# The samples' layer spread over the prompt's steps, in a two-input transformer layer on 8 cores

## The edit

The samples' separate pass behind step 7 is gone. Their projections run in step 0, each behind the last prompt group that reads the same weight block, with the block still in its slot; their retention runs in the late part ahead of step 0. Each of the eight late parts turns one chunk of cached keys as before, but then takes the samples' scores, exponentials and value products with that chunk at once (four heads side by side in column groups) and adds them up in SBUF; the chunk's values are loaded to SBUF in the same part. The output projection, feed-forward and down projection of the samples' 64 rows run in step 7 behind the prompt's, on the same weight blocks. The copies KTs and VSs in DRAM are gone. The diff, cut:

```diff
+S_BEHIND = {7: F5, 11: 1, 19: 0, 27: 2, 31: 4, 39: 6, 43: 3}
+S_STAGES = {3: (0, 0), 5: (0, 1), 7: (0, 2), 9: (0, 3), 12: (1, 0), 14: (1, 1), 16: (1, 2), 18: (1, 3)}
+S_HEADS = {13: 1, 22: 0, 33: 4}
...
+            last = (("w used", key),) if x == X_LAST[key[2]] and (i > 0 or x not in S_BEHIND) else ()
...
+    def pe_sample_group(self, pe, w, cb):
+
...
+        key, cb = ("Wi", 0, cb), 5 if cb == F5 else cb
+        W = self.w_view(self.place[key])
+        w.wait_ge(*m.at("hT", "S"))
+        w.wait_ge(*self.freed(7, ("drained", "S", cb)))
+        for g in range(4 if cb == 6 else 1):
+            for k in range(8):
+                if cb == 6:
+                    mm = pe.matmul(ps[:, 7, g * 64:(g + 1) * 64], lhsT=W[:, k, g * 128:(g + 1) * 128], rhs=self.hS[:, k, :], start=k == 0, stop=k == 7)
+                else:
+                    mm = pe.matmul(ps[0:64, 7, :], lhsT=self.hS[:, k, :], rhs=W[:, k, :], start=k == 0, stop=k == 7)
+        mm.then_inc(*m.inc("pe_proj", ("acc", "S", cb), ("w used", key)))
...
+    def pe_sample_retention(self, pe, w, q, stage):
+
...
+        if stage == 0:
+            w.wait_ge(*m.at("headT", "S", 4))
+            w.wait_ge(*m.at("headT", "S", 3))
+            w.wait_ge(*self.freed(6, ("U drained", ("s", q))))
+            for h in range(4):
+                mm = pe.matmul(ps[rows, 6, h * 32:(h + 1) * 32], lhsT=self.keTS[:, h, rows], rhs=self.qdS[:, h, rows], start=True, stop=True)
+            mm.then_inc(*m.inc("pe_ret", ("sret qk", q)))
+        elif stage == 1:
+            w.wait_ge(*m.at("shb", q))
+            w.wait_ge(*m.at("sret scores", q))
+            w.wait_ge(*m.at("drained", "S", 5))
+            for h in range(4):
+                cut, out = slice(h * 128, (h + 1) * 128), ps[:, 6, 128 + h * 32:160 + h * 32]
+                pe.matmul(out, lhsT=self.SbS[:, cut], rhs=self.qdS[:, h, rows], start=True, stop=False)
+                mm = pe.matmul(out, lhsT=self.vRS[rows, cut], rhs=self.PmS[rows, h * 32:(h + 1) * 32], start=False, stop=True)
+            mm.then_inc(*m.inc("pe_ret", ("sret o", q)))
+        elif stage == 2:
+            w.wait_ge(*m.at("sret sq", q))
+            pe.matmul(ps[:, 6, 256:384], lhsT=self.onesf[:, :], rhs=self.et[:, 0, 0:128], start=True, stop=True).then_inc(*m.inc("pe_ret", ("sret ss", q)))
+        else:
+            w.wait_ge(*m.at("sret scaled", q))
+            for h in range(4):
+                cut = slice(h * 128, (h + 1) * 128)
+                mm = pe.matmul(ps[:, 6, cut], lhsT=self.keS[rows, cut], rhs=self.vRS[rows, cut], start=True, stop=True)
+            mm.then_inc(*m.inc("pe_state", ("U", ("s", q))))
 
...
+    def pe_chunk(self, pe, w, c, k):
...
+        m, ps, psT = self.m, self.ps, self.psT
+        q, u = c // 4, c % 4
+        rows = slice(32 * q, 32 * q + 32)
+        if k in (3, 5):
+            p, bank = k // 5, 3 - k // 5
+            w.wait_ge(*m.at("chunk k", c))
+            w.wait_ge(*self.freed(bank, ("chunk kT", c, p)))
+            for half in range(2):
+                h = 2 * p + half
+                for kt in range(4):
+                    t = pe.transpose(psT[:, bank, half * 512 + kt * 128:half * 512 + (kt + 1) * 128], self.vst[:, kt, h * 128:(h + 1) * 128], self.identb[:, :])
+            t.then_inc(*m.inc("pe_transposed", ("chunk pair", c, p)))
+        elif k in (10, 14):
+            a = (k - 10) // 4
+            half = slice(64 * a, 64 * a + 64)
+            w.wait_ge(*m.at("chunk kT", c, 1))
+            w.wait_ge(*m.at("headT", "S", 0))
+            w.wait_ge(*self.freed(3, ("chunk exp", c, a)))
+            for h in range(4):
+                mm = pe.matmul(ps[32 * h:32 * h + 32, 3, :], lhsT=self.qS[half, h, rows], rhs=self.kst[half, h, :], start=True, stop=True)
+            mm.then_inc(*m.inc("pe_chunk", ("chunk qk", c, a)))
+        elif k == 18:
+            w.wait_ge(*m.at("chunk exp", c, 1))
+            w.wait_ge(*self.freed(3, ("chunk PT", c)))
+            for a in range(2):
+                for kt in range(4):
+                    t = pe.transpose(psT[:, 3, (4 * a + kt) * 128:(4 * a + kt + 1) * 128], self.vst[:, a, kt * 128:(kt + 1) * 128], self.identb[:, :])
+            t.then_inc(*m.inc("pe_chunk", ("chunk P turned", c)))
+        elif k == 19 and u == 3:
+            w.wait_ge(*m.at("headT", "S", 1))
+            w.wait_ge(*self.freed(3, ("self exp", q)))
+            for a in range(2):
+                half = slice(64 * a, 64 * a + 64)
+                for h in range(4):
+                    mm = pe.matmul(ps[32 * h:32 * h + 32, 3, 32 * a:32 * a + 32], lhsT=self.qS[half, h, rows], rhs=self.kS[half, h, rows], start=True, stop=True)
+                mm.then_inc(*m.inc("pe_chunk", ("self qk", q, a)))
+                w.wait_ge(*m.at("self qk", q, a))
+        elif k == 20 and u == 3:
+            w.wait_ge(*m.at("self exp", q))
+            w.wait_ge(*m.at("self zero", q))
+            w.wait_ge(*self.freed(3, ("self PT", q)))
+            for a in range(2):
+                t = pe.transpose(psT[0:64, 3, 128 * a:128 * a + 128], self.vst[:, 0, 64 * a:64 * a + 64], self.identb[:, :])
+            t.then_inc(*m.inc("pe_chunk", ("self P turned", q)))
+        elif k == 22:
+            w.wait_ge(*m.at("chunk PT", c))
+            w.wait_ge(*m.at("chunk v", c))
+            w.wait_ge(*self.freed(2, ("chunk acc", c)))
+            if u == 3:
+                w.wait_ge(*m.at("self PT", q))
+                w.wait_ge(*m.at("vS"))
+            for a in range(2):
+                for kt in range(4):
+                    for h in range(4):
+                        mm = pe.matmul(ps[32 * h:32 * h + 32, 2, 128 * a:128 * a + 128], lhsT=self.turned(a, kt, h), rhs=self.tokb[:, kt, h * 128:(h + 1) * 128],
+                                       start=kt == 0, stop=kt == 3 and u < 3)
+                if u == 3:
+                    for h in range(4):
+                        mm = pe.matmul(ps[32 * h:32 * h + 32, 2, 128 * a:128 * a + 128], lhsT=self.vst[0:64, 1, 128 * a + 32 * h:128 * a + 32 * h + 32],
+                                       rhs=self.vS[:, h * 128:(h + 1) * 128], start=False, stop=True)
+            mm.then_inc(*m.inc("pe_chunk", ("chunk V", c)))
+
+    def turned(self, a, kt, h):
+
+        at = (4 * a + kt) * 128 + 32 * h
+        return self.vst[:, 2 + at // 512, at % 512:at % 512 + 32]
...
     def pe_sample_out(self, pe, w):
+
+        m, ps = self.m, self.ps
         for c2 in range(2):
-            self.pe_out_part(pe, w, "S", c2, 0, 4 + c2, (4, 5, 6, 7, 0, 1, 2, 3), 64)
+            key = ("Wo", NS - 1, c2)
+            W = self.w_view(self.place[key])
+            for q in range(2):
+                w.wait_ge(*m.at("oS", q))
+                w.wait_ge(*m.at("sret out", q))
+            w.wait_ge(*self.freed(c2, ("o gated", "S", c2)))
+            for k in range(8):
+                mm = pe.matmul(ps[0:64, c2, :], lhsT=self.oS[:, k, :], rhs=W[:, k, :], start=k == 0, stop=k == 7)
+            mm.then_inc(*m.inc("pe_proj", ("o acc", "S", c2), ("w used", key)))
...
+        mm.then_inc(*m.inc("pe_ff", ("ff u", st, j), *(last if i < NS - 1 else ())))
+        if i == NS - 1:
+            w.wait_ge(*m.at("hT", "NS"))
+            w.wait_ge(*self.freed(j % 2, ("ffT", "S", j)))
+            for part in range(2):
+                for k in range(8):
+                    mm = pe.matmul(ps[:, j % 2, 64 * part:64 * part + 64], lhsT=W[:, k, 256 * part + fc * 128:256 * part + (fc + 1) * 128], rhs=self.hNS[:, k, :],
+                                   start=k == 0, stop=k == 7)
+            mm.then_inc(*m.inc("pe_ff", ("ff", "S", j), *last))
...
+        last = (("w used", key),) if s == 3 else ()
+        mine = done + (last if i < NS - 1 else ())
+        if mine:
+            mm.then_inc(*m.inc("pe_ff", *mine))
+        if i == NS - 1 and s == 3:
+            if bi == 0:
+                w.wait_ge(*self.freed(2 + half, ("y gated", "S", half)))
+            for kk in range(k0, k1):
+                w.wait_ge(*m.at("ffT", "S", kk))
+                mm = pe.matmul(ps[0:64, 2 + half, :], lhsT=self.ffS[:, kk, :], rhs=W[:, kk - k0, :], start=kk == 0, stop=kk == NKF - 1)
+            mm.then_inc(*m.inc("pe_ff", *((("y acc", "S", half),) if bi == 2 else ()), *last))
...
     def tensor_program(self, pe, w):
...
             self.pe_group(pe, w, 0, x)
+            if x == 3:
+                self.pe_sample_hT(pe, w, "S", self.xnS, 7)
+            if x in S_BEHIND:
+                self.pe_sample_group(pe, w, S_BEHIND[x])
+            if x in S_HEADS:
+                self.pe_sample_heads(pe, w, S_HEADS[x])
             if x == 11:
                 self.pe_bias_tables(pe, w)
         for k in range(N_SEG):
             self.pe_late(pe, w, -1, k)
             if k % 3 == 2:
                 self.pe_ada(pe, w, k // 3)
...
+            if k in S_STAGES:
+                self.pe_sample_retention(pe, w, *S_STAGES[k])
         for i in range(NS):
...
-        for p in range(4):
```

(107 more changed lines are left out.)

711 lines of the change are left out of this document (339 added, 372 removed).

## What the kernel has to compute

```python
h = rms_norm(x, g_norm1) * (1.0 + scale1) + shift1
z = jnp.einsum('bld,de->ble', h, w_in)
qa, ka, va, qr, kr, vr, gr = jnp.split(z, SPLITS, axis=-1)
...
if k_hist is None:
    oa = diff_attention_blocked(qa, ka, va, pos, rel_bias, lam, g_subln, lam_init)
    ...
    S_new, orr = retention_scan(S0, qr, kr, vr, log_gamma)
else:
    k_all = jnp.concatenate([k_hist.astype(ka.dtype), ka], axis=1)
    v_all = jnp.concatenate([v_hist.astype(va.dtype), va], axis=1)
    ...
    oa = diff_attention(qa, k_all, v_all, pos, k_pos, rel_bias, lam, g_subln, lam_init)
    S_new, orr = retention_chunk(s_hist.astype(jnp.float32), qr, kr, vr, log_gamma)
orr = rms_unit(orr).astype(x.dtype).reshape(B, L, H_R * DV_R) * jax.nn.silu(gr)
o = jnp.concatenate([oa.reshape(B, L, H_A * DV_A), orr], axis=-1)
x = x + gate1 * jnp.einsum('ble,ed->bld', o, w_out)
h2 = rms_norm(x, g_norm2) * (1.0 + scale2) + shift2
ff = jax.nn.silu(jnp.einsum('bld,df->blf', h2, w_ff_gate)) * jnp.einsum('bld,df->blf', h2, w_ff_up)
x = x + gate2 * jnp.einsum('blf,fd->bld', ff, w_ff_down)
```

## Where the time went without the edit

| | us |
|---|---|
| Time, median of 3 runs | 4080.89 (3803.17 to 4220.28) |
| Profiled execution, its time | 3804.61 |
| Profiled execution, span of the slowest core | 3803.1 |
| TensorE busy with matmuls | 3249.3 (85%) |
| ScalarE busy | 1915.1 (50%) |
| VectorE busy | 1706.2 (45%) |
| GpSimd busy | 349.5 (9%) |
| The chain that ended last: TensorE, DMA, ScalarE, VectorE | 69%, 10%, 8%, 7% |

### Its profile

How to read it: one execution, slowest core, us unless ns; L and a number is a source line. 1 busy time by engine, 2 the same in 40 slices (tenths; PEclk the granted TensorE clock), 3 DMA queues, 4 the chain that set the end, 5 groups by cost and what they waited for, 6 DMA issues and landing times.

```text
span 3803.1 us, 59615 instructions; the slowest of 8 cores (3775.9 to 3803.1 us)
## 1 busy us (share of the span) xinstructions
PE 3249.3 (85%) x19678; PEld 1374.0 (36%) x19678; DVE 1706.2 (45%) x2978; ACT 1915.1 (50%) x2979; POOL 349.5 (9%) x547
## 2 busy tenths in 40 slices
PE   4867676789988999989999989999999999998745
PEld 3333233334433443344333433334333342223334
DVE  2524332454455445643565346643465435663121
ACT  3244312653375237732775267762777617992142
POOL 1310131001000100010011000100011000000000
PEclk9968888999999999999999999999999999999856
DMA  8867899425442544344434453335434243223426
GB/s 156 147 126 159 173 181 214 150 84 159 157 156 80 146 163 156 95 127 179 154 101 115 144 198 98 104 102 185 154 99 115 72 172 107 63 62 122 166 87 233
DMA packets 248273, 519.10 MB, mean 136 GB/s; under 512 B 38809, under 2 KB 185440, under 8 KB 220456
## 3 DMA queue, kind: packets, MB, share of 16 engines
q1 hardware_dynamic: 129658, 329.93, 26.0%
q0 software_dynamic: 118320, 185.37, 21.8%
HBM read 489.22 MB, written 87.30 MB: 152 GB/s over the span
## 4 chain that ended last, share of the span: by engine, by line
PE 69%; DMA 10%; ACT 8%; DVE 7%; issue 6%; POOL 0%; DVEq 0%; ACTq 0%; POOLq 0%; SPq 0%
PE psall L788 12%; PE psall L931 12%; PE psall L914 8%; PE psall L1120 8%; PE psall L1124 8%; PE psall L1141 6%; PE psall L1087 3%; PE psall L966 3%; DMA s_wring<-wu 3%; ACT s_ffT L1573 2%; DMA s_ktb<-KT 2%; PE psall L976 2%; PE psall L786 1%; DMA s_wring<-w_ada 1%; PE psall L743 1%
## 5 line engine op out<-in xcount | busy, mean ns | idle before, releaser
L1573 ACT ACTIVATE s_ffT<-psall 128x1024 bf16<-128x1024 f32 (+3 forms) x1024 | 967.6, 988 | 305.0 <-PE psall L914 194.4
L931 PE MATMUL psall<-s_ffT,s_vsb 128*128 128x512 bf16 (+2 forms) x2304 | 681.8, 381 | 5.6 <-ACT s_ffT L1573 4.5
L914 PE MATMUL psall<-s_qT,s_ktb 64*128 64x512 bf16 (+2 forms) x2304 | 448.1, 381 | 94.8 <-ACT s_ffT L1573 53.4
L1120 PE MATMUL psall<-s_hN,s_wring 128*128 128x512 bf16 (+1 forms) x1584 | 360.1, 372 | 63.4 <-DMA s_wring<-wu 50.2
L2157 DVE TENSOR_TENSOR s_lg<-s_lg,s_ffT 128x1024 f32<-128x1024 f32 x296 | 363.9, 1229 | 109.1 <-ACT s_ffT L1573 99.8
L788 PE MATMUL psall<-s_wring,s_hO 128*128 128x512 bf16 x1536 | 372.4, 383 | 18.4 <-DVE s_lg L2188 9.1
L2196 DVE TENSOR_TENSOR s_ffT<-psall,s_lg 128x512 bf16<-128x512 f32 (+1 forms) x198 | 126.6, 640 | 540.9 <-PE psall L1124 508.6
L1597 ACT ACTIVATE s_lg<-psall 128x512 f32<-128x512 f32 (+1 forms) x198 | 110.0, 556 | 514.5 <-PE psall L1120 513.7
L1141 PE MATMUL psall<-s_wring,s_ffT 128*128 128x512 bf16 (+1 forms) x1452 | 348.8, 389 | 8.5 <-DMA s_wring<-wd 5.1
L1124 PE MATMUL psall<-s_hN,s_wring 128*128 128x512 bf16 (+1 forms) x1584 | 349.7, 366 | 0.0
L914 PEld LDWEIGHTS psall<-s_qT,s_ktb 64*128 64x128 bf16 x2304 | 117.6, 93 | 543.0 <-issue 541.7
(11 more groups left out here) (271 smaller groups left out, 3553.5 us busy)
## 6 DMA issues: line engine op xcount, KB each, us to landing
s_wring<-Wgu SPq DMA_DIRECT2D x88, 1024.0 KB, 5.5
s_wring<-Wi SPq DMA_DIRECT2D x55, 1024.0 KB, 6.1
s_ktb<-KT SPq DMA_DIRECT2D x288, 128.0 KB, 2.3
s_vsb<-VS SPq DMA_DIRECT2D x288, 128.0 KB, 2.1
s_wring<-Wd SPq DMA_DIRECT2D x32, 1024.0 KB, 5.9
s_rt<-rope POOLq DMA_DIRECT2D x88, 256.0 KB, 4.0
s_wring<-w_in POOLq DMA_DIRECT2D x16, 1024.0 KB, 18.5
s_xo<-xs POOLq DMA_DIRECT2D x32, 512.0 KB, 6.0
```

What stands on the lines that cost most here:

```text
L914: mm = pe.matmul(self.ps[:, b, c0:512], lhsT=self.ktb[half, n % KV, cut], rhs=self.qT[half, h, c0:512], start=True, stop=True)
L931: mm = pe.matmul(ps[:, 4 + k, c0:512], lhsT=self.vsb[:, n % KV, cut], rhs=self.P[:, g % RING, k, c0:512], start=first, stop=last)
L1120: mm = pe.matmul(ps[:, bg, 0:T], lhsT=W[:, k, fc * 128:(fc + 1) * 128], rhs=self.hN[:, k, 0:T], start=k == 0, stop=k == 7)
L1573: act.activation(out=self.P[:, g % RING, :, c0:512], in_=ps[:, b0:b0 + 2, c0:512], func=AF.Exp, scale=0.125, bias=bias).then_inc(*m.inc("a ...
```

## On the chip

Run time went down by 3.1%.

Over four timed executions the changed kernel took 3857.4 us in the median (3684.9 to 4069.8), the kernel before 3944.1 us (3803.2 to 4220.3). Their ratio is 0.9685, with a 95% interval of 0.9644 to 0.9727: faster by 3.1%.

What follows compares the result with a forecast made beforehand. It took the samples' separate tail as wholly on the path and TensorE as full in the prompt's segments that receive the work: 3803 - 221 + 32 + 31 + 20 = 3665, plus some 7 of stalls, 3672 us; 8 in 10 between 3640 and 3720.

Steps and rivals of the forecast that it cites:

- That the tail lies wholly on the path: Samples' pass behind the prompt's last residual: the change takes all 224 us off the end, less about 3, so -221 us.
- Step 7, +32 us: Samples' work in step 7: wide matmuls 13 us, gate and up about 11, transposes and longer residual and norm chain 8.
- Step 0, +20 us: Samples' projections in step 0: 48 wide matmuls, 10 us, plus round trips that hold weight slots longer; +20 us together.
- The cached chunks, 3.9 us each, +31 us: Eight cache chunks: each eight wide score matmuls, at most 1.7 us, and 40 transposes and narrow value matmuls, about 2.2 us.
- No term for the saved copies through memory: The forecast's sum counted no time for the removed copies of the samples' cache in DRAM.
- The way to be slower: In-order TensorE held by each chunk's 1 MB value load, 8 x 18.5 = 148 us, making 3820 us; slower given 0.02.
- stalls: Some 7 us added to the sum of 3665 us, making 3672 us.

## Looking back

### Why the prediction was right in its direction, and where it was off

The main cause of the gain is that the samples' separate pass behind the last step is gone. In the kernel before, 224 us of the slowest core lay behind the prompt's last residual, with TensorE busy about half of the time, for 100 us of it at a granted clock of 0.50. Leaving just that pass out of the kernel before took it from 3803.3 to 3585.8 us, 217.5 less; the prediction had 221. The same work inside the prompt's steps costs 98.4 us (3684.7 with it, 3586.3 without), so that 119 us are left as gain.

Two steps of the prediction failed. It charged the cached chunks with TensorE's matmuls alone, 31 us, and put what they do to the prompt's own attention parts at nothing; together that measured 60.7 us. And it took one span of 3803.1 us for the time of the kernel before, which put the median of the executions outside its range.

- **That the tail lies wholly on the path, 224 us less 3 for a store.** Right in its mechanism, as the 217.5 us show; the 3 us should have been 6, as that is what the kernel before still takes behind the samples' last residual (3797.1 to 3803.1). The work is cheaper inside the steps because it shares what is there: no weight block is loaded for the samples alone, its hand-overs lie behind the prompt's matmuls, and in step 7 it runs at the full clock. The samples' gate and up matmuls are an example: 0.43 us for eight in the tail, 13.9 / 44 = 0.32 us for eight inside, where the granted clock is 1.00. The busy times inside step 7 (columns as in the groups of lines):

```profile
L1189 PE MATMUL psall<-s_hO,s_wring 128*128 128x64 bf16 x352 | 13.9, 193 | 0.0
L1217 PE MATMUL psall<-s_wring,s_hO 128*64 128x512 bf16 x44 | 10.6, 382 | 0.0
L1150 PE MATMUL psall<-s_wring,s_oS 128*64 128x512 bf16 x16 | 3.6, 380 | 0.0
```

- **Step 7, +32 us.** Somewhat too high. The output, feed-forward and late part of step 7 grew by 3.5 + 9.8 + 9.3 = 22.6 us. The wide matmuls were sized well (10.6 + 3.6 = 14.2 us busy, 13 forecast); the 8 us for transposes and a longer norm chain were too much, as the output part, in which most of them lie, grew by 3.5 with the samples' 16 output matmuls in it.
- **Step 0, +20 us, of which half for round trips that hold weight slots.** Too high as well: that stretch became 18.6 us longer, but the samples' work there costs 14.6 (217.2 us with it, 202.6 without, both without the chunk work), and 3.6 belong to the first chunk. The projections' matmuls alone are 11.5 + 1.1 us busy, so about 2 us were lost to anything else, held slots included:

```profile
L824 PE MATMUL psall<-s_wring,s_ktb 128*64 128x512 bf16 x48 | 11.5, 382 | 0.0
...
L822 PE MATMUL psall<-s_ktb,s_wring 128*128 128x64 bf16 x32 | 1.1, 193 | 0.0
```

- **The cached chunks, 3.9 us each, +31 us.** This is the term that was wrong by most. With the samples' work on the cached chunks left out alone the kernel took 3624.0 us, so it costs 60.7, twice the term. The matmul time was even sized too high, 3.9 us against 2.0 measured in one late part: four score matmuls in four column groups took 0.40 us together, not 4 x 0.216. The Trainium skill, TensorEngine Tiling (Array Packing), Key Properties, says that different tiles of the array can execute matmuls in parallel; the 0.40 us agree. What was left out weighs more. The seven late parts between two steps, the down projections in which the chunk work lies, are 30.8 us longer by the chunk work, and only 15 us of that are its own matmuls; 9 us are added idle time, and 7 us are other matmuls that take longer, where the granted clock stood at 0.50 for 63.5 us instead of 44.1. And the attention parts, in which 0.1 us of its matmuls lie, lost 21 us in the mean of the cores by one profile of the changed kernel and 14 by another. There TensorE's waits for keys rose from 23.8 us to 36.4 and 31.6, and what in the chunk work brings that about stays open.
- **No term for the saved copies through memory.** Right for the time: without any of the samples' work the changed kernel, which has no copies, took 3586.3 us, and the kernel before without its separate pass, which still makes them, 3585.8. But the removed store of turned keys had a side effect that the prediction didn't see: in GpSimd's queue it had held the loads of the next input rows (4 x 512 KB) until 17 us into each attention. Without it they start at 4 us, among 4 MB of weights, and the key loads land later. With these loads held back again attention parts 1 to 5 fell from 954.5 to 942.8 us in the mean of the cores, and TensorE's waits for keys from 31.6 to 24.7. The time, 3648.1 us against 3658.7, is not clear of noise. The Trainium skill, DMA: Bandwidth & Descriptors, Issuing engines are not separate DMA queues, says that the DMAs of all engines run on the same 16 DMA engines and interleave. The traces agree: the key loads, issued by SyncE at the start of the attention, land after 9.1 us in the mean when GpSimd's loads are held, and after 11.2 when they are not.
- **The way to be slower, that values of a chunk hold TensorE 18.5 us each.** It did not happen: the values had landed at least 35 us before their first matmul, and no wait before it was for a load.
- **The time of 3672 us, range 3640 to 3720.** The median of the four executions, 3857.4 us, lies outside. The step that failed here is the base of the sum: it is one span of 3803.1 us, near the lowest of the times before (3803 to 4220 us, median 4081), and the range leaves no room for that spread, which the changed kernel has too (3685 to 4070). Against its two fastest executions, 3684.9 and 3686.0 us, the forecast was 13 us too low, and the terms add up to it: 98.4 us put back instead of 90 (the chunks 30 us over their term, step 0 and step 7 together 15 under, and 7 us had been set aside for stalls), and 217.5 us taken away instead of 221. That the sum came so near is in part luck: most of its largest miss, 30 us, was made up by the 15 us that two terms had too much and the 7 us for stalls.

### What to carry to other kernels

A small, latency-bound pass at the end of a kernel is worth its whole span when it can follow the large pass on the same weight blocks: here 217 us turned into 98, of which the matmuls that were moved in are about 57 (12.6 in step 0, 28.1 in step 7, 8 x 2.0 in the chunks). When costing such a move, count per inserted piece the matmul time, then the hand-overs and the clock that they cost the matmuls around them, then what the removal of an old transfer lets start earlier. A store or a wait that seems only a cost can be what keeps bulk loads out of the way of a small load that the next part waits for; look at the issue times before and after in the first microseconds of each part.

### What was not expected of the hardware

A 128 KB key load issued by SyncE lands in 2.1 us in the median of the kernel, but in 9.0 to 15.4 us in a stretch in which 9.3 MB are moved in 30 us (309 to 313 GB/s in the mean). The amount does not set the delay by itself: in the kernel before, 10.5 MB were moved in such a stretch (351 GB/s), and the key loads took 9.2 us.

Small stages placed between dense matmuls can cost clock beyond their own time: with the samples' work on the cached chunks in the seven late parts the granted clock stood at 0.50 for 63.5 us of them instead of 44.1, and the down projection's matmuls there took 285.7 us instead of 280.4.

The cores also drift apart: the attention of step 7 starts 36 us apart between the cores in the changed kernel although all run the same program, and the spans lie 41 us apart (3642.3 to 3683.2). In the profile of the kernel before the spans lie 27 us apart (3775.9 to 3803.1), which is why the mean over the cores fell by 131 us and the slowest core only by 120. Why they drift was not looked into.
